# A linear-attention recurrence regrouped from chunks of 64 tokens to pairs of chunks, 128 columns a product

## The diff under test

The eight prompt chunks are taken as four pairs of 128 tokens, and the meta tokens as a chunk of 16 of their own. The levels still work inside chunks of 64; the block between the two chunks of a pair is one product of the first chunk's keys, decayed to its end, with the second chunk's decayed queries. After it VectorE multiplies the first chunk's keys by the second's total decay and the second chunk's queries by the first's. GpSimd and ScalarE put the blocks together as `ATT` of 128 by 128 for each head and pair. A step of the recurrence then makes one state product over 128 rows, transposes 128 columns, does two sample sequences, and makes an output of 128 columns, half of the heads after each sequence.

```diff
         BC, _, odd_a = region("BC", [P, GH, GW], F32)
+        ATT, att_at, _ = region("ATT", [P, GH, NSUP, 2 * CH], F32, odd_a - GH * NSUP * 2 * CH * 4)
...
-        ATT, _, _ = region("ATT", [P, 2, GW], F32)
+        ATC, _, _ = region("ATC", [P, 2, 8 * CH], F32)
+        ATX, _, _ = region("ATX", [48, GH, 48], F32)
         STATE, _, _ = region("STATE", [P, 2, GH, GDV], F32)
         LK, _, _ = region("LK", [P, 2, 2, GW], F32)
         assert top[0] <= ffn_top
         top[0] = odd_a
         EB, _, _ = region("EB", [P, GH, NCH - 1 + DB], F32)
-        VR, _, _ = region("VR", [P, 2, 2 * GDV], F32)
-        KR, _, _ = region("KR", [P, 2, 2 * GDK], F32)
...
@@ -811,6 +817,15 @@
             og = gemms["og"]
             pool.wait_ge(att_done, 14)
             pool.memset(QZ, 0.0).then_inc(pads0, 1)
+            pool.wait_ge(att_ev, 14)
+            pool.wait_ge(lev_e, 14)
+            pool.wait_ge(qe_x, 2)
+            pool.wait_ge(pads0, 3)
+            pool.memset(ATT[CH:P, :, :, 0:CH], 0.0).then_inc(pads0, 1)
+            for p in range(2):
+                pool.wait_ge(pads0, 4 + p)
+                rows = slice(CH * p, CH * p + CH)
+                pool.tensor_copy(ATT[rows, :, :, CH * p:CH * p + CH], ATC[rows, :, :].rearrange("p a (j q) -> p a j q", q=CH).rearrange("p a (x j) q -> p (a x) j q", x=2)).then_inc(pads0, 1)
             with pool.Fori(0, og.iters - 1) as i:
                 for j in range(2):
                     lo_at(og, i, 1 + j)
...
             act.wait_ge(od_pe, 1)
             act.wait_ge(kh_ready, 2)
             act.activation(V3[0:NS, :, :], PS[0:NS, 4:6, :], ACT.Copy)
-            for par in range(2):
-                ins = act.activation(VR[64 * par:64 * par + NS, 0, :], PS[0:NS, 4 + par, :], ACT.Copy)
-            ins.then_inc(od_act, 1)
+            act.activation(VR[0:NS, 0, :, :], PS[0:NS, 4:6, :], ACT.Copy)
+            act.activation(VR[NS:NS + META, 0, :, :], PS[0:META, 6:8, :], ACT.Copy).then_inc(od_act, 1)
             og = gemms["og"]
             for j in range(2):
...
-            def chunk_ev(c):
-
-                act.wait_ge(vk_tr, c + 1)
-                if c == 1:
-                    act.wait_ge(od_pe, 3)
-                if c >= 2:
-                    act.wait_ge(o_done, c - 1)
-                for par in range(2):
-                    act.activation(VR[64 * par:64 * par + CH, (c + 1) % 2, :], PS[0:CH, par, :], ACT.Copy)
-                for par in range(2):
-                    ins = act.activation(KR[64 * par:64 * par + CH, (c + 1) % 2, :], PS[0:CH, 2, 2 * GDK * par:2 * GDK * par + 2 * GDK], ACT.Copy)
-                ins.then_inc(vk_ev, 1)
-
-            chunk_ev(0)
+            def chunk_ev(n):
+
+                act.wait_ge(vk_tr, n)
+                if n == 2:
+                    act.wait_ge(od_pe, 4)
+                if n >= 2:
+                    act.wait_ge(o_done, n - 1)
+                act.activation(VR[:, n % 2, :, :], PS[:, 0:2, :], ACT.Copy)
+                act.activation(KR[:, n % 2, :], PS[:, 2, :], ACT.Copy).then_inc(vk_ev, 1)
+
             act.wait_ge(od_pe, 2)
-            act.activation(K3[0:NS, :], PS[0:NS, 7, :], ACT.Copy).then_inc(od_act, 1)
-            act.wait_ge(od_act, 2)
+            act.activation(K3[0:NS, :], PS[0:NS, 7, :], ACT.Copy)
+            act.activation(KR[NS:NS + META, 0, :], PS[0:META, 4, :], ACT.Copy).then_inc(od_act, 1)
+            act.wait_ge(od_pe, 3)
+            act.wait_ge(pads0, 6)
+            for hp in range(2):
+                ins = act.activation(ATT[0:CH, 2 * hp:2 * hp + 2, :, CH:2 * CH], PS[CH * hp:CH * hp + CH, 6, :].rearrange("p (x j q) -> p x j q", x=2, q=CH), ACT.Copy)
+            ins.then_inc(od_act, 1)
+            act.wait_ge(od_act, 3)
             act.activation(K3[NS:2 * NS, :], K3[0:NS, :].bitcast(F32), ACT.Copy)
             act.activation(V3[2 * NS:3 * NS, :, :], V3[0:NS, :, :].bitcast(F32), ACT.Copy).then_inc(od_act, 1)
-            for c in range(1, NCP):
-                chunk_ev(c)
-                if c == 2:
+            for n in range(1, NSUP + 1):
+                chunk_ev(n)
+                if n == 2:
                     hi(og.slab0 + 1)
             act.wait_ge(oi_done, DB)
...
                 bank = 4 + 2 * (v % 2)
-                ps = PS[:, bank:bank + 2, :].rearrange("p a n -> p (a n)")
                 mask = CG[:, G_MASK + CH * n:G_MASK + CH * n + CH].bitcast(I32)
-                ins = dve.copy_predicated(ATT[:, hp, 0:WP].rearrange("p (c q) -> p c q", q=CH), mask.unsqueeze(1).to_broadcast([P, NCP, CH]),
-                                          ps[:, 0:WP].rearrange("p (c q) -> p c q", q=CH))
-                if n >= 4:
-                    for par in range(2):
-                        rows = slice(64 * par, 64 * par + NS)
-                        ins = dve.copy_predicated(ATT[rows, hp, WP:GW], mask[rows, 0:NS], ps[rows, WP:GW])
+                ins = dve.copy_predicated(ATC[:, hp, :].rearrange("p (c q) -> p c q", q=CH), mask.unsqueeze(1).to_broadcast([P, 8, CH]),
+                                          PS[:, bank, :].rearrange("p (c q) -> p c q", q=CH))
+                if n >= 2:
+                    x = slice(0 if n >= 4 else NS, NS + META)
+                    ins = dve.copy_predicated(ATX[x, 2 * hp:2 * hp + 2, x], mask[x, x].unsqueeze(1).to_broadcast([x.stop - x.start, 2, x.stop - x.start]),
+                                              PS[x, bank + 1, 0:2 * CH].rearrange("p (h q) -> p h q", q=CH)[:, :, x])
                 ins.then_inc(att_ev, 1)
...
             dve.wait_ge(qe_ready, 2)
             dve.tensor_copy(QZ.rearrange("p (b x) -> p b x", b=DB)[:, :, 0:GH * NS].rearrange("p b (h n) -> p b h n", n=NS)[:, :, :, 0:DT],
                             G[:, 0:GH, WP:GW].rearrange("p h (b t) -> p b h t", t=DT)).then_inc(qe_ready, 1)
+            decay = lambda member: EB[:, :, 1:NCP].rearrange("p h (j m) -> p h j m", m=2)[:, :, :, member]
+            spread = lambda member: decay(member).unsqueeze(3).to_broadcast([P, GH, NSUP, CH])
+            member = lambda t0, m: G[:, t0:t0 + GH, CH:WP].rearrange("p h (j m q) -> p h j m q", m=2, q=CH)[:, :, :, m, :]
             dve.wait_ge(od_act, 1)
             dve.tensor_tensor(V3[NS:2 * NS, :, :], PS[0:NS, 4:6, :], V3[0:NS, :, :].bitcast(F32), ALU.subtract).then_inc(tok_lo, 1)
+            dve.wait_ge(od_pe, 3)
+            dve.tensor_tensor(member(GH, 0), member(GH, 0), spread(1), ALU.mult).then_inc(kh_ready, 1)
+            dve.tensor_tensor(member(0, 1), member(0, 1), spread(0), ALU.mult).then_inc(qe_ready, 1)
             dve.wait_ge(od_act, 2)
             dve.tensor_tensor(K3[2 * NS:3 * NS, :], PS[0:NS, 7, :], K3[0:NS, :].bitcast(F32), ALU.subtract).then_inc(tok_lo, 1)
 
...
-            for c in range(NCP):
-                dve.wait_ge(u_done, c + 1)
-                if c >= 2:
-                    dve.wait_ge(o_done, c)
+            dve.wait_ge(qe_ready, 4)
+            dve.tensor_tensor(EBS[:, :, :], decay(0), decay(1), ALU.mult).then_inc(eb_ready, 1)
+
+            def new_state(n):
+
+                dve.wait_ge(u_done, n + 1)
+                if n >= 2:
+                    dve.wait_ge(o_done, n)
+                if n == 1:
+                    dve.wait_ge(eb_ready, 2)
                 for h in range(GH):
                     u = PS[:, 5 + h % 2, GDV * (h // 2):GDV * (h // 2) + GDV]
-                    dst = STATE[:, (c + 1) % 2, h, :]
-                    if c == 0:
+                    dst = STATE[:, (n + 1) % 2, h, :]
+                    if n == 0:
                         dve.tensor_copy(dst, u).then_inc(s_new, 1)
                     else:
-                        dve.wait_ge(s_new, GH * (c - 1) + h + 1)
-                        dve.scalar_tensor_tensor(dst, STATE[:, c % 2, h, :], EB[:, h, c:c + 1], u, ALU.mult, ALU.add).then_inc(s_new, 1)
-                if c:
-                    new_states(c - 1)
-                if c < DB:
-                    own_keys(c)
-                chunk_out(c)
-
-            dve.wait_ge(od_pe, 4)
+                        dve.wait_ge(s_new, GH * (n - 1) + h + 1)
+                        dve.scalar_tensor_tensor(dst, STATE[:, n % 2, h, :], EBS[:, h, n - 1:n], u, ALU.mult, ALU.add).then_inc(s_new, 1)
+
+            new_state(0)
+            own_keys(0)
+            own_keys(1)
+            chunk_out(0)
+            for n in range(1, NSUP + 1):
+                new_state(n)
+                for b in (2 * n - 2, 2 * n - 1):
+                    new_states(b)
+                    if b + 2 < DB:
+                        own_keys(b + 2)
+                chunk_out(n)
+
+            dve.wait_ge(od_pe, 5)
             dve.tensor_copy(G[:, 8:16, WP:GW].rearrange("p (h e) n -> p h e n", e=2), PS[:, 7, GDV:2 * GDV].rearrange("p (e h n) -> p h e n", e=2, n=NS)).then_inc(oi_ev, 1)
             dve.tensor_scalar(COLS[:, COL_GN:COL_GN + 2], COLS[:, COL_GN:COL_GN + 2], float(GDV), None, ALU.mult).then_inc(osc, 1)
...
                     pe.wait_ge(att_ev, v - 1)
```

(182 more changed lines are left out.)

## The program it belongs to

```python
def gla_scan(q, k, v, loga, S, chunk):
    ...
    def step(S, xs):
        qc, kc, vc, gc = xs
        b = jnp.cumsum(gc, axis=1)
        o_inter = jnp.einsum('bthd,bhde->bthe', qc * jnp.exp(b), S)
        diff = b[:, :, None] - b[:, None, :]
        decay = jnp.exp(jnp.where(causal, diff, -jnp.inf))
        att = jnp.einsum('bthd,bshd,btshd->bths', qc, kc, decay)
        o_intra = jnp.einsum('bths,bshe->bthe', att, vc)
        bl = b[:, -1]
        S = jnp.exp(bl)[..., None] * S + jnp.einsum('bshd,bshe->bhde', kc * jnp.exp(bl[:, None] - b), vc)
        return S, o_inter + o_intra
...
def odd_prompt(h, w_in, wgu, bg, gn, w_out):
    ...
    o_m, S = gla_scan(head(q), head(k), head(v), head(la), S0, N_META)
    o_r, S = gla_scan(tail(q), tail(k), tail(v), tail(la), S, math.gcd(GLA_CHUNK, L - N_META))
```

## Where the time went without the edit

| | us |
|---|---|
| median of 3 runs | 1676.58 |
| lowest, highest | 1655.49, 1679.5 |
| the profiled execution, its own time | 1671.01 |
| its span, first to last instruction | 1669.2 |
| TensorE matmul busy in the span | 1564.8 (94%) |
| VectorE, ScalarE, GpSimd busy | 530.1, 556.9, 561.8 |
| mean granted TensorE clock | 0.939 of full |

### Profiler output for the unedited kernel

How to read it: one execution, slowest core, us unless ns; L and a number is a source line. 1 busy time by engine, 2 the same in 40 slices (tenths; PEclk the granted TensorE clock), 3 DMA queues, 4 the chain that set the end, 5 groups by cost and what they waited for, 6 DMA issues and landing times.

```text
span 1669.2 us, 28454 instructions
## 1 busy us (share of the span) xinstructions
PE 1564.8 (94%) x11986; PEld 1452.5 (87%) x11986; DVE 530.1 (32%) x1091; ACT 556.9 (33%) x749; POOL 561.8 (34%) x234
## 2 busy tenths in 40 slices
PE   6868979999999999999989889999999999999997
PEld 5837847589999999999978887779989999999996
DVE  5299754623111101011315853334331011001113
ACT  4353344632433312222335324113343342122232
POOL 4422112432433343333354731003342433333240
PEclk9979996999999999999989988659999999999999
DMA  5422140132222223222221202232112222322221
GB/s 143 145 102 97 53 179 1 55 124 77 76 77 92 76 82 100 85 72 79 84 76 51 65 14 76 76 97 86 60 65 86 93 71 76 98 91 77 71 79 54
DMA packets 116840, 136.04 MB, mean 81 GB/s; under 512 B 5848, under 2 KB 111594, under 8 KB 114705
## 3 DMA queue, kind: packets, MB, share of 16 engines
q1 hardware_dynamic: 112949, 113.91, 21.8%
q0 software_dynamic: 3456, 20.97, 3.5%
q10 hardware_dynamic: 356, 0.03, 0.0%
HBM read 127.14 MB, written 7.94 MB: 81 GB/s over the span
## 4 chain that ended last, share of the span: by engine, by line
PE 85%; DVE 6%; ACT 4%; issue 2%; DMA 2%; POOL 1%; SPq 0%; DVEq 0%; ACTq 0%; POOLq 0%
PE PS L1871 67%; PE PS L2148 2%; PE PS L2415 2%; PE PS L2413 2%; PE PS L2452 1%; DVE SC L1360 1%; PE PS L2381 1%; PE PS L2072 1%; PE PS L2366 1%; PE PS L2088 1%; PE PS L2162 1%; DMA CA<-in_consts_a 1%; PE PS L2130 1%; DVE BC L1669 1%; DVE NRM L1292 1%
## 5 line engine op out<-in xcount | busy, mean ns | idle before, releaser
L1871 PE MATMUL PS<-HHI,WHI 128*128 128x280 f32 x2304 | 642.9, 296 | 16.9 <-POOL WLO L633 5.5
L1871 PE MATMUL PS<-HLO,WHI 128*128 128x280 f32 x2304 | 638.2, 294 | 0.0
L633 POOL TENSOR_TENSOR WLO<-RAW,WHI 128x2048 fp32r<-128x2048 f32 (+2 forms) x89 | 365.4, 4105 | 746.3 <-ACT WHI L847 588.0
L1871 PE MATMUL PS<-HHI,WLO 128*128 128x280 f32 x2304 | 487.4, 293 | 0.0
L1871 PEld LDWEIGHTS PS<-HHI,WHI 128*128 128x128 f32 x2304 | 440.4, 191 | 23.5 <-issue 12.7
L1871 PEld LDWEIGHTS PS<-HLO,WHI 128*128 128x128 f32 x2304 | 440.1, 191 | 0.0
L1871 PEld LDWEIGHTS PS<-HHI,WLO 128*128 128x128 f32 x2304 | 370.7, 191 | 0.0
L847 ACT ACTIVATE WHI<-RAW 128x2048 fp32r<-128x2048 f32 x87 | 166.1, 1909 | 149.3 <-PE PS L1871 146.4
L1871 PE MATMUL PS<-ALO,WHI 128*128 128x280 f32 x704 | 192.8, 291 | 0.0
L1871 PE MATMUL PS<-AHI,WHI 128*128 128x280 f32 x704 | 192.8, 291 | 0.0
L1635 DVE TENSOR_TENSOR AT<-PS,SG 128x560 f32<-128x560 f32 x44 | 32.7, 742 | 474.0 <-PE PS L1871 474.0
(11 more groups left out here) (345 smaller groups left out, 1638.5 us busy)
## 6 DMA issues: line engine op xcount, KB each, us to landing
RAW<-in_ffn_w_gate SPq DMA_DIRECT2D x22, 1024.0 KB, 5.3
RAW<-in_ffn_w_up SPq DMA_DIRECT2D x22, 1024.0 KB, 5.3
RAW<-in_ffn_w_down SPq DMA_DIRECT2D x16, 768.0 KB, 4.7
RAW<-in_w_in_odd SPq DMA_DIRECT2D x12, 1024.0 KB, 5.3
RAW<-in_ffn_w_down SPq DMA_DIRECT2D x16, 640.0 KB, 4.2
RAW<-in_w_in_even SPq DMA_DIRECT2D x7, 1024.0 KB, 5.3
RAW<-in_w_out_even SPq DMA_DIRECT2D x4, 1024.0 KB, 5.1
SIN<-in_state_gla SPq DMA_DIRECT2D x8, 512.0 KB, 4.8
```

What stands on the lines that cost most here:

```text
L633: pool.tensor_tensor(WLO[:, par, 0:kc, :], RAW[:, par, 0:kc, :], WHI[:, par, 0:kc, :].bitcast(F32), ALU.subtract).then_inc(lo_done, 1)
L1871: ins = pe.matmul(acc[a][:, half, 0:HALF], w[:, slot, k, c0:c0 + P], x[:, k0 + k, HALF * half:HALF * half + HALF], start=first and n == 0 ...
```

## Timing with the edit

Faster: a run takes 3.9% less time than it did.

| | before, us | after, us |
|---|---|---|
| median | 1669.49 (4 runs) | 1606.36 (4 runs) |
| lowest, highest | 1655.49, 1679.5 | 1592.8, 1611.16 |
| span of the profiled execution | 1669.2 | 1609.1 |
| mean granted clock | 0.939 | 0.955 |

The ratio is 0.9614, with a 95% interval of 0.9512 to 0.9717. The kernel became faster by 63 us (medians), against a forecast of 1628 us and a range of 1608 to 1650.

A forecast was written before the change was run, and what follows sets the result against it. TensorE was taken to bound the recurrence, 109 us: output products 69 to 17 or 30, the rest 40 to 36 to 40, lead 3 to 5 longer. Saving 35 to 53, likeliest 49, gave 1628 us, range 1608 to 1650.

The forecast's parts named there:

- the sum behind it: Whole kernel: recurrence stage of 53 to 70 us after the change, lead 3 to 5 longer; saved 35 to 53, likeliest 49.
- TensorE bounds the stretch: Recurrence, chunk 1's first state product to the last product before the next weight tile: TensorE sets 109 us, 13.6 a chunk.
- the turn between row counts keeps weight loads from hiding: Output products: alternating 64-row and 128-row weights seems to stop loads hiding behind matmuls; 182 to 310 ns a record against 72.
- The products at 131 ns a record and full clock, 17 us, or about 30 at half: Output products of the recurrence: records fall from 256 to 128, taking 17 us or about 30, against 69 before.
- The rest of the loop, 40 us, left nearly as it is at 36 to 40: Recurrence without output products: state products, transposes, sequences and waits, 40 us before, stay at 36 to 40.
- The lead, 3 to 5 us longer: Work ahead of the recurrence: 16 cross blocks, two decay multiplies and attention-block copies add 3 to 5 us.
- The stalls that could have made it slower, 25 us a pair: Recurrence: GpSimd copies, state loads and a 15 us lead stall every pair at low clock; about 1682 us; slower 0.03.

## Afterwards

### Why the prediction was right in kind and short in size

The main cause of the gain: in the kernel before, every output was made of a product over 128 rows (against the state) and one over 64 rows (against the values), in turn. Each turn cost time of its own, and in the stream of 64-column products with a turn at every one TensorE was granted only half its clock for most of the loop (a mean of 0.63). The pair kernel has 128 rows on both sides, so the turn is gone. This is shown by taking the turn alone out of the kernel before: with chunks of 64 kept and only the value products widened to 128 rows (over the other head's values as well), the loop fell from 108.8 to 57.9 us and the whole kernel from 1667.5 to 1613.2 us (ratio 0.9715, 0.9649 to 0.9781), at full clock throughout the loop. With the same products of the old kernel merely reordered to half the turns the loop fell to 63.2 us and the kernel from 1665.6 to 1620.4 us (ratio 0.973, 0.9674 to 0.9786). The pair itself, half as many products, brought the loop from 57.9 to 41.2 us; 14.2 of these 16.7 us are 128 records fewer at 111 ns.

The forecast started from 1676.58 us, the median of three runs. From there its range allowed a saving of 27 to 69 us, and the 63 us lie inside; but the sum behind it gave 35 to 53 us, and the loop and its lead gave 66 (67.7 less 1.4). The miss is in that sum.

Point by point:

- *That TensorE bounds the stretch, and that the turn between row counts keeps weight loads from hiding.* The first is right: TensorE was busy for 108.0 of the loop's 108.8 us. That the turn costs time is right and shown: 182 ns a record with the turn and 111 ns without at 64 columns, 208 ns with and 111 ns without at 128 columns, all at full clock. That it does so by holding back the weight loads fits the two groups below, from the kernel before and from the run with the value products over all 128 rows: the loads of the value products stood idle for 6.4 us with the turn and for 0.4 us without. What the engine does during a turn no trace shows. The Trainium skill, page "TensorEngine Tiling (Array Packing)", section Key Properties, says that a change of tiling mode drains TensorE. The 71 and 97 ns that a record cost more with the turn agree with it.

```profile
L2415 PEld LDWEIGHTS PS<-ATT,VR 64*128 64x128 f32 x144 | 27.0, 246 | 6.4 <-issue 0.4
...
L2415 PEld LDWEIGHTS PS<-ATT,VR 128*128 128x128 f32 x144 | 21.3, 192 | 0.4 <-issue 0.4
```

- *The products at 131 ns a record and full clock, 17 us, or about 30 at half.* The shape taken from elsewhere in the trace (112 by 112 by 112) was close; measured were 111 ns and 14 us. Allowing half clock for the 30 us is where the first part of the miss lies.
- *The rest of the loop, 40 us, left nearly as it is at 36 to 40.* This is the step that failed, the term that was mis-sized: state products, transposes, sequences and waits measured 27 us (41.2 less 14.2). The 40 us were 109 less 69 us of output products, and 69 is a sum of busy times of records that overlap; in the chain of waits of the kernel before the products took 60.6 us and the rest 48.2. And that rest had been read at a granted clock of about 0.6, and was carried over as if that clock belonged to the stretch. It went with the output products: with the value products alone widened to 128 rows, and no instruction of the rest changed, the rest took 30.1 us of the chain, and the eight records of a state product 1.13 us where they had taken 2.06. The pairs took off the last 3 us.
- *The lead, 3 to 5 us longer.* Too much: it grew by 1.4 us, as GpSimd's new copies (1009.24 to 1013.34 us) ran beside the second gate tile, which ended at 1015.95.
- *The stalls that could have made it slower, 25 us a pair.* They came only in small. The first pair took 11.9 us and the other three 9 to 11 us each, with waits of 1.2 and 1.1 us for VectorE's states in the second and the fourth. Ahead of the first of these waits one of VectorE's key products (L1810) took 2.36 us, where the others took 0.48, while GpSimd worked on a weight slab from 1036.01 to 1040.54 us, and a state load of 4.7 us landed at 1040.77. Which of the two held VectorE no run here settles.

So the loop was forecast at 53 to 70 us and took 41.2. The clock, which the prediction named and then held low in most of its sum, is the larger part of what the turn had cost. A chunk of the kernel before took 13.8 us (1083.94 to 1097.74), one without the turn 7.25 (1041.34 to 1048.59). Its products at full clock would have taken 16 x 0.363 = 5.8 us (0.363 us is the spacing of two records from 1062.75 to 1064.93), and 3.6 without the turn; so, as an estimate, about 2.2 us of the difference of 6.5 us a chunk are the turns themselves, and 4.3 us the clock: over the eight chunks some 18 of the 50.9 us, which leaves some 33 to the clock. The timeline of TensorE in the kernel before shows both levels inside one chunk (start, duration, line, count):

```profile
1091.66 0.43 PE L2415 MATMUL PS<-ATT,VR 64*128 64x64 f32 x2
1092.02 0.43 PE L2413 MATMUL PS<-G,STATE 128*128 128x64 f32 x2
...
1093.55 0.69 PE L2415 MATMUL PS<-ATT,VR 64*128 64x64 f32 x2
1094.17 0.69 PE L2413 MATMUL PS<-G,STATE 128*128 128x64 f32 x2
```

The first two start 0.36 us apart, at full clock; the later ones, the same instructions, 0.62 us apart, at half. In chunks 2 to 7 the state products and transposes ran at half clock, the clock came back while the products of the sample sequence ran, and it fell again within the output products; in chunk 8 it stayed at half.

What brings the clock down isn't one thing. Turns at every product with 64 columns gave 0.50 to 0.67 for most of the loop; half the turns, 0.80 to 1.00; turns at every product with 128 columns, 1.00 from 1030 us on; 64 columns without turns, 1.00 in the old chunks, and in pairs 1.00 from 1030 us until the last pair, where it fell to half soon after TensorE had waited 1.27 us for VectorE. (The old chunks without turns had the same wait, of 1.28 us, and kept their clock; so did the pairs with turns, at 1.27 us; the reordered old chunks lost theirs after 1.28 us.) What exactly tips it these runs don't settle.

### What to carry to other kernels

Where float32 matmuls over different row counts alternate on TensorE, try first to group them by row count, or to fill up the rows: here the order alone was worth 2.7% of the kernel, and equal rows 2.9%, where the whole rewrite gave 3.9%. The run with equal rows filled them with another head's values; what it would cost to have zeros there was not measured. Before a stretch's cost is carried over into a forecast, look at the clock in which it was read, ask whether the part that is to go is the one that set it, and take the split from times that don't overlap.

### What the runs showed of the hardware

A float32 product with 128 columns of weights took 111 ns a record at full clock whether 64 or 128 columns passed, so the second 64 columns were free here; at half clock one of 64 columns took 215 ns. The Trainium skill, page "TensorE: Matmul & The Clock Gate", section LDWEIGHTS, has a weight load's time go by its columns and not by its rows. By its formula 128 columns take 107 ns (an estimate from that page). The 111 ns lie close to it; the 215 ns at half clock don't, nor do the 72 ns a record of the first chunk of the kernel before, whose 16 records all had 64 rows, some the lower and some the upper: there the measured times decide. Halving the rows of every second product made a record slower (208 ns against 111): fewer rows were cheaper only where the neighbours had as few, as in those 16 records.
